# A prologue in another order for a hybrid decoder layer: gates' product, norm, keys' unit and first head's rows

### What does this kernel compute?

```python
def rmsnorm(x, w):
    return x * lax.rsqrt(jnp.mean(x * x, axis=-1, keepdims=True) + EPS) * w

def mixer(u, st, w_in, ...):                      # u = rmsnorm(x, norm_pre_mix)
    proj = jnp.einsum('btd,dc->btc', u, w_in)
    mq, mk, mv, mo, mi, mf, gq, gk, gv, gz, ga, gb = _split_cols(proj, IN_SIZES)
    li = mi + b_i                                 # the four gates: 8 columns each
    lf = jax.nn.log_sigmoid(mf + b_f)
    lg = -jnp.exp(A_log) * jax.nn.softplus(ga + dt_bias)
    beta = jax.nn.sigmoid(gb)
    ...                                           # cumulative sums of lf and lg per head,
    G = jnp.cumsum(lg, axis=1)                    # decay between tokens t and j:
    decay = jnp.where(causal, jnp.exp(G[:, :, None, :] - G[:, None, :, :]), 0.0)
    A = jnp.where(strict, beta[:, :, None, :] * kk * decay, 0.0)
```

### What does the change do?

- The gates' product goes first on TensorE, and their weights are loaded behind the first quarter of the input and split behind its first quarter's split. Head 0's first own-token unit comes behind it; the other three come behind the keys' unit GK, which now is the second of each head's units (`T_UNITS, GK` and `DONE`).
- GpSimd no longer squares and adds two quarters of the input; ScalarE squares all four and VectorE adds all four.
- The constants' table is loaded from SyncE's queue behind the first unit, not from ScalarE's at the start.
- The split of GV goes behind the scans, that of MK behind the gates' remaining rows; the exponentials `eg` and `end` go before GV's split.
- Head 0's row is spread to the 128 partitions by one product of a row of ones with `rows_b` (`first_rows`) and a copy by ScalarE (`hb`), before part 31; the other heads' rows still go through DRAM. The gates' columns go before part 34, not 36.

```diff
 OUT_ORDER = [x for h in range(H) for x in (h, H + h)]
-T_UNITS, GK, GV, MK, MV = (0, 1, 3, 4), 2, 5, 6, 7
+T_UNITS, GK, GV, MK, MV = (0, 2, 3, 4), 1, 5, 6, 7
 T0, T1, T2, T3 = T_UNITS
-DONE = [2, 4, 12, 14, 16, 24, 32, 40]
+DONE = [2, 10, 12, 14, 16, 24, 32, 40]
 TQ_AT = 18
-COLS_AT = 36
+ROWS_AT = 31
+COLS_AT = 34
 RAW_SLOTS, HI_SLOTS = 12, 2
...
 
-        a_pool = Steps(sem("a_pool"), "wgz eps sq0 ad0 ae0 sq1 ad1 ae1 zst zcs pads zcol")
-        a_act = Steps(sem("a_act"), "uh0 uh1 uh2 uh3 wgh sq2 sq3 ln r ea abs exp ln1 bexp iexp em eg end wl kh")
-        a_dve = Steps(sem("a_dve"), "clear uo0 xn0 uo1 xn1 uo2 xn2 uo3 xn3 wgl ad2 ae2 ad3 ae3 gates gb selr z0 z1 li0 li1 an lf lb sp lfv lgv bsc gsc c t8 mx ng msc rown it wlp wls ngg kh0 kh1 kh2 kh3"
+        a_pool = Steps(sem("a_pool"), "wgz eps zst zcs pads zcol")
+        a_act = Steps(sem("a_act"), "uh0 wgh uh1 uh2 uh3 sq0 sq1 sq2 sq3 ln r ea abs exp ln1 bexp eg end iexp em wl kh hb")
+        a_dve = Steps(sem("a_dve"), "clear uo0 xn0 wgl uo1 xn1 uo2 xn2 uo3 xn3 ad0 ae0 ad1 ae1 ad2 ae2 ad3 ae3 gates gb selr z0 z1 li0 li1 an lf lb sp lfv lgv bsc gsc c t8 mx ng msc rown it wlp wls ngg kh0 kh1 kh2 kh3"
                       + " gb gown egi nb bc mo cols cg0 cg1 cg2 cg3")
-        a_pe = Steps(sem("a_pe"), "gates ss cols")
+        a_pe = Steps(sem("a_pe"), "gates ss hb cols")
 
...
                 sp.dma_start(x_t[:, 4 * q:4 * q + 4, :], A["x_t"][:, 4 * q:4 * q + 4, :]).then_inc(x_in[q], 16)
-            sp.dma_start(wg_raw[:, :, :], A["w_gates"]).then_inc(gates_in, 16)
+                if q == 0:
+                    sp.dma_start(wg_raw[:, :, :], A["w_gates"]).then_inc(gates_in, 16)
             for u in range(UNITS):
...
                     sp.dma_start(raw[RAW_AT[u]][:, a:b], src[:, a:b]).then_inc(arrival(u, n)[0], 16)
+                if u == 0:
+                    sp.dma_start(cst[:, :], A["table"]).then_inc(const_in, 16)
                 if u == 1:
...
             pool.memset(eps_c[:, 1:2], 1.0).then_inc(*a_pool.step("eps"))
-            for q in (0, 1):
-
-                need(pool, (a_dve, 0, f"xn{q}"))
-                pool.tensor_tensor(four(x_t, q), four(x_t, q), four(x_t, q), ALU.mult).then_inc(*a_pool.step(f"sq{q}"))
-                for n, name in ((2, "ad"), (1, "ae")):
-                    pool.wait_ge(a_pool.sem, a_pool.done)
-                    pool.tensor_tensor(x_t[:, 4 * q:4 * q + n, :], x_t[:, 4 * q:4 * q + n, :], x_t[:, 4 * q + n:4 * q + 2 * n, :],
-                                       ALU.add).then_inc(*a_pool.step(f"{name}{q}"))
-
             need(pool, (a_pe, 0, "ss"))
...
             cached_rows(0)
-            need(pool, (a_dve, 0, "egi"), (a_act, 0, "wl"))
+            need(pool, (a_dve, 0, "egi"), (a_act, 0, "end"), (a_act, 0, "iexp"))
             pool.dma_start(rows_d, rows_b[:, :]).then_inc(rows_out, 16)
             pool.wait_ge(rows_out, 16)
-            for h in range(2):
-                broadcast_rows(h)
+            broadcast_rows(1)
             need(pool, (a_dve, 0, "cols"))
...
             act.dma_start(norms[:, :], A["norms"]).then_inc(norms_in, 16)
-            act.dma_start(cst[:, :], A["table"]).then_inc(const_in, 16)
             def runner(own, it):
...
                 ins.then_inc(*a_act.step(f"uh{q}"))
-            act.wait_ge(gates_in, 16)
-            need(act, (a_pool, 0, "wgz"))
+                if q == 0:
+                    act.wait_ge(gates_in, 16)
+                    need(act, (a_pool, 0, "wgz"))
+                    for n in range(4):
+                        ins = act.activation(wg_hi[:, :, QUAD * n:QUAD * n + H], wg_raw[:, :, H * n:H * n + H], ACT.Copy)
+                    ins.then_inc(*a_act.step("wgh"))
             for q in range(4):
-                ins = act.activation(wg_hi[:, :, QUAD * q:QUAD * q + H], wg_raw[:, :, H * q:H * q + H], ACT.Copy)
-            ins.then_inc(*a_act.step("wgh"))
-            for q in (2, 3):
                 a(f"sq{q}", four(x_t, q), four(x_t, q), ACT.Square, (a_dve, 0, f"xn{q}"), dep=False)
...
             a("ln1", lag[:, :], lag[:, :], ACT.Ln, bias=eps_c[0:GATE_ROWS, 1:2])
+            a("bexp", beta[:, 0, :], yf[:, 2, :], ACT.Exp, (a_dve, 0, "lb"))
+            a("eg", beta[:, 1, :], g_row[:, :], ACT.Exp, (a_dve, 0, "gsc"))
+            a("end", rows_b[:, B_E:B_E + 1], g_row[:, 2 * P - 1:2 * P], ACT.Exp)
             for half in range(2):
                 split_hi(act, GV, half)
-            a("bexp", beta[:, 0, :], yf[:, 2, :], ACT.Exp, (a_dve, 0, "lb"))
-            for half in range(2):
-                split_hi(act, MK, half)
             own_rows(0)
...
             a("em", src_of(6)[:, OWN0:T], m_row[:, OWN0:T], ACT.Exp, (a_dve, 0, "msc"), scale=-1.0)
-            a("eg", beta[:, 1, :], g_row[:, :], ACT.Exp, (a_dve, 0, "gsc"))
-            a("end", rows_b[:, B_E:B_E + 1], g_row[:, 2 * P - 1:2 * P], ACT.Exp)
+            for half in range(2):
+                split_hi(act, MK, half)
             a("wl", src_of(1)[:, 0:T], src_of(1)[:, 0:T], ACT.Exp, (a_dve, 0, "wls"))
...
                 split_hi(act, MV, half)
+            a("hb", bcast[:, 0, :], psum[:, 5, 0:B_W], ACT.Copy, (a_pe, 0, "hb"), dep=False)
             swish(0, "k")
...
 
-            pe.wait_ge(const_in, 16)
             def squares(q):
-                need(pe, (a_pool if q < 2 else a_dve, 0, f"ae{q}"))
+                need(pe, (a_dve, 0, f"ae{q}"))
                 return mm(psum[:, 3, 0:TU], mean, x_t[:, 4 * q, :], q == 0, q == 3)
...
                     if i == T0 and at == 0:
-                        need(pe, (ev, h - 1, "tqm"), (a_dve, 0, "uo3"))
+                        need(pe, (ev, h - 1, "tqm"))
                     for j in (2 * at, 2 * at + 1):
...
 
-            for part in range(DONE[T1]):
-                unit_part(0, part)
-
             need(pe, (a_dve, 0, "wgl"))
...
             ins.then_inc(*a_pe.step("gates"))
+            for part in range(DONE[T0]):
+                unit_part(0, part)
+            pe.wait_ge(const_in, 16)
             for q in range(4):
...
 
-            for part in range(DONE[T1], DONE[MV]):
+            def first_rows():
+
+                need(pe, (a_dve, 0, "egi"), (a_act, 0, "end"), (a_act, 0, "iexp"))
+                mm(psum[:, 5, 0:B_W], ones[0:1, :], rows_b[0:1, :]).then_inc(*a_pe.step("hb"))
+
+            for part in range(DONE[T0], DONE[MV]):
                 if part == TQ_AT:
                     transpose_own(0)
+                if part == ROWS_AT:
+                    first_rows()
                 if part == COLS_AT:
...
                 ins.then_inc(*a_dve.step(f"xn{q}"))
-            need(dve, (a_act, 0, "wgh"))
+                if q == 0:
+                    need(dve, (a_act, 0, "wgh"))
+                    for n in range(4):
+                        at = slice(QUAD * n, QUAD * n + H)
+                        ins = tt(wg_lo[:, :, at], wg_raw[:, :, H * n:H * n + H], wg_hi[:, :, at].bitcast(F32), ALU.subtract)
+                    ins.then_inc(*a_dve.step("wgl"))
             for q in range(4):
-                at = slice(QUAD * q, QUAD * q + H)
-                ins = tt(wg_lo[:, :, at], wg_raw[:, :, H * q:H * q + H], wg_hi[:, :, at].bitcast(F32), ALU.subtract)
-            ins.then_inc(*a_dve.step("wgl"))
-            for q in (2, 3):
                 need(dve, (a_act, 0, f"sq{q}"))
...
             a("gb", ts, gates[:, :], gates[:, :], bias_q[:, 0:1], None, ALU.add)
+            dve.wait_ge(const_in, 16)
             a("selr", tt, sel_r[:, :], C("sel", LO + HQ), r_all[0:LO + HQ, TU - HQ:TU], ALU.mult, dep=False)
...
             a("sp", stt, yf[:, 1, F], quad(gates, 2), 0.0, quad(lag, 2), ALU.max, ALU.add, dep=False)
-            for half in range(2):
-                split_lo(dve, GV, half)
             a("lfv", tt, yf[:, 0, F], yf[:, 0, F], valid[:, 0, :], ALU.mult)
...
             for half in range(2):
-                split_lo(dve, MK, half)
+                split_lo(dve, GV, half)
             a("wlp", ts, src_of(1)[:, 0:T - DEC], src_of(0)[:, 0:T - DEC], r_at(OWN_P - 1), None, ALU.add)
...
                 a(f"kh{n}", ts, src_of(5)[:, x:z], g_row[:, x:z], -1.0, g_row[:, z - 1:z], ALU.mult, ALU.add)
+            for half in range(2):
+                split_lo(dve, MK, half)
             a("gb", tt, rows_b[:, B_GB:B_G], g_row[:, :], yf[:, 2, :], ALU.add)
             a("gown", copy, rows_b[:, B_G:B_EG], g_row[:, OWN0:T])
-            take(0, GV)
             need(dve, (a_act, 0, "eg"))
...
             a("mo", copy, m_out[:, :], m_row[:, END_P:T:END_S - END_P])
+            take(0, GV)
 
...
 
-                dve.wait_ge(rows_in[h % 2], 16 * (h // 2 + 1))
+                if h == 0:
+                    need(dve, (a_act, 0, "hb"))
+                else:
+                    dve.wait_ge(rows_in[h % 2], 16 * ((h + 1) // 2))
                 need(dve, (g_pe, h - 1, "o"))
...
                     g(f"e{t}", stt, dec[:, s0:s0 + n], kept(B_GB + s0, n), col(t, 2), C("cap_strict")[:, s0:s0 + n], ALU.add, ALU.min, dep=False)
```

### What does the profiler show before the change?

How to read it: one execution, slowest core, us unless ns; L and a number is a source line. 1 busy time by engine, 2 the same in 40 slices (tenths; PEclk the granted TensorE clock), 3 DMA queues, 4 the chain that set the end, 5 groups by cost and what they waited for, 6 DMA issues and landing times.

```text
span 883.3 us, 11409 instructions; the slowest of 8 cores (877.1 to 883.3 us)
## 1 busy us (share of the span) xinstructions
PE 737.1 (83%) x4486; PEld 430.0 (49%) x4486; DVE 286.5 (32%) x719; ACT 220.0 (25%) x567; POOL 48.7 (6%) x110
## 2 busy tenths in 40 slices
PE   0998999999999999999999899766666666665765
PEld 0795778868777787777843333211111111111112
DVE  5685464555646455464431300000000000000002
ACT  4452452434426344442421100000000000000001
POOL 5010010100101010010100000000000000000000
PEclk9999999999999999999999899999999999999998
DMA  8999656384745736565399999999999999999993
GB/s 264 349 328 301 217 142 220 108 208 139 209 144 132 251 117 180 177 173 183 111 312 339 337 339 338 339 347 340 339 341 345 341 336 347 341 339 334 347 340 115
DMA packets 34586, 232.06 MB, mean 263 GB/s; under 512 B 4669, under 2 KB 5061, under 8 KB 7397
## 3 DMA queue, kind: packets, MB, share of 16 engines
q1 hardware_dynamic: 32869, 226.86, 76.5%
q0 software_dynamic: 1376, 3.85, 3.4%
q10 hardware_dynamic: 288, 0.61, 0.2%
HBM read 228.83 MB, written 2.49 MB: 262 GB/s over the span
## 4 chain that ended last, share of the span: by engine, by line
PE 46%; DMA 40%; DVE 6%; ACT 5%; issue 3%; SPq 0%; ACTq 0%; DVEq 0%
DMA raw<-in_w_down 29%; PE psum L835 28%; PE psum L839 7%; PE psum L841 5%; PE psum L840 5%; DMA raw<-in_w_gate_up 4%; DMA raw_states<-in_w_down 4%; ACT sg L615 2%; ACT whi L434 1%; DMA x_t<-in_x_t 1%; DMA bcast<-gate_rows 1%; DVE u_hl L1191 1%; DVE wlo L440 1%; DMA gate_rows<-rows_b 1%; DVE dec L1175 1%
## 5 line engine op out<-in xcount | busy, mean ns | idle before, releaser
L835 PE MATMUL psum<-raw,u 128*36 128x512 f32 x656 | 155.6, 605 | 69.6 <-DMA raw<-in_w_gate_up 65.5
L839 PE MATMUL psum<-u_hl,whi 128*128 128x276 f32 x512 | 163.0, 318 | 0.0
L841 PE MATMUL psum<-u_hl,wlo 128*128 128x276 f32 x512 | 148.3, 290 | 0.0
L840 PE MATMUL psum<-u_hl,whi 128*128 128x276 f32 x512 | 147.9, 289 | 0.0
L835 PEld LDWEIGHTS psum<-raw,u 128*36 128x36 f32 x656 | 34.8, 113 | 186.9 <-DMA raw<-in_w_gate_up 118.9
L839 PEld LDWEIGHTS psum<-u_hl,whi 128*128 128x128 f32 x512 | 96.3, 188 | 14.6 <-issue 11.0
L835 PE MATMUL psum<-raw,fh 128*36 128x512 f32 x304 | 73.1, 598 | 28.9 <-DMA raw<-in_w_down 28.8
L840 PEld LDWEIGHTS psum<-u_hl,whi 128*128 128x128 f32 x512 | 96.7, 189 | 0.0
L841 PEld LDWEIGHTS psum<-u_hl,wlo 128*128 128x128 f32 x512 | 96.4, 188 | 0.0
L1175 DVE TENSOR_SCALAR gu_rows<-psum,r_ffn 36x512 f32<-36x512 f32 x11 | 8.3, 757 | 246.7 <-PE psum L835 246.7
L835 PE MATMUL psum<-raw,u_own 128*39 128x512 f32 x256 | 65.5, 624 | 22.0 <-DVE u_own L1175 22.0
(11 more groups left out here) (243 smaller groups left out, 756.6 us busy)
## 6 DMA issues: line engine op xcount, KB each, us to landing
raw<-in_w_gate_up SPq DMA_DIRECT2D x82, 1024.0 KB, 33.0
raw<-in_w_in SPq DMA_DIRECT2D x64, 1024.0 KB, 9.1
raw<-in_w_down SPq DMA_DIRECT2D x37, 1024.0 KB, 33.2
raw<-in_w_out SPq DMA_DIRECT2D x16, 1024.0 KB, 6.7
raw_states<-in_w_down SPq DMA_DIRECT2D x6, 1024.0 KB, 32.7
raw_states<-in_w_gate_up SPq DMA_DIRECT2D x6, 1024.0 KB, 33.4
x_t<-in_x_t SPq DMA_DIRECT2D x4, 552.0 KB, 10.5
bcast<-gate_rows POOLq DMA_DIRECT2D x8, 202.5 KB, 6.9
```

Of the source, the lines that this page charges most:

```text
L835: return pe.matmul(out, a, b, start=start, stop=stop, skip_group_check=True)
L839: pe.matmul(out, w_high, u_hl[:, k, 0, :], start=start, stop=False)
L840: pe.matmul(out, w_high, u_hl[:, k, 1, :], start=False, stop=False)
L841: return pe.matmul(out, w_low, u_hl[:, k, 0, :], start=False, stop=stop)
```

### What were the times without the change?

| what | before |
|---|---|
| time, median of 3 runs | 888.07 us (887.19 to 940.9) |
| the profiled execution | 885.14 us |
| its span, slowest core (others 877.1 to 883.3) | 883.3 us |
| PE, PEld busy | 737.1 us (83%), 430.0 us (49%) |
| DVE, ACT, POOL busy | 286.5 us (32%), 220.0 us (25%), 48.7 us (6%) |
| DMA | 232.06 MB, mean 263 GB/s |

### What was predicted before the run?

TensorE was taken as the bound through the heads, the weights waiting for it. Gains of 2.3 us (start) and 3.1 us (row), about 5.5 us after small adjustments, gave 888.1 - 5.5 = 882.5 us, range 878.5 to 887.0.

### Faster or slower?

New time over old: 0.9914, so faster.

The changed kernel takes 879.63 us (median; 878.82 to 879.89) where the kernel before took 887.63 us beside it: ratio 0.9914, 95% interval 0.9894 to 0.9933, so 7.6 us less (5.9 to 9.4), a real gain well under 2%. Medians count every run, while ratios, and the gains in us that are taken from them, leave out runs in which the cores of one die showed a lower clock (here one of the kernel before at 940.9 us; without it its median is 887.19 us). The profiled execution took 879.89 us. The span of the slowest core went from 883.3 us (core 2) to 878.1 us (core 3).

The account below looks back on a forecast made before the run.

Parts of the forecast that it names:

- 2.3 us at the start: Start: the keys' unit begins at about 30.1 us instead of 35.0, less 2.6 us for an own-token unit moved behind it.
- 3.1 us at head 0's row: Head 0's first rows: spreading the row by a product some 10 us earlier removes VectorE's 3.1 us wait for its load.
- VectorE still gets to its additions at about 24.2: Start: VectorE reaches the additions of the input's squares at about 24.2 us, as before, then does eight (4.6 us).
- should just fit in front of TensorE: Prologue: other moves (value unit's split behind the scans, more additions on VectorE) fit without delaying TensorE.
- which I had at 2.6 us: Start: the own-token unit moved behind the keys' unit takes half of 5.29 us, perhaps less than at the cold start.
- the bound (TensorE through the heads, so that a lead stays): From 120 to 600 us TensorE is busy 458 of 480 us, so head 0's shift moves everything behind it.
- VectorE's wait for the row goes: Head 0's first rows: VectorE, free at 66.57 us, no longer waits 3.1 us for the row from DRAM.
- the rival of a loss, 890 us: Strongest way to slower: GV's low part comes late and memory takes back the earlier FFN stream, ending at 890 us.
- its condition: The loss rival's condition: GV's low part comes several us late, behind scans that wait for VectorE's longer additions.
- TensorE's remaining wait at head 0's first key product: Before head 0's first key product: of TensorE's 4.27 us wait about 1.2 us remain.
- well under 1 us: Head 0's row: the product that spreads it and the copy cost well under 1 us.

### Why was the prediction right, and why its gain was too small?

The prediction was 882.5 us, 878.5 to 887.0, from a gain of 2.3 us at the start and 3.1 us at head 0's row. Measured were 879.63 us, a gain of 7.6 us. The direction and the range held; both terms of the sum were too small, for different reasons, and two costs were not in it. That the time stayed in the range is in part luck: the start won far more than its term had, and costs that nobody had forecast took part of it back.

**The main cause.** The gain is head 0 brought forward: its first key product starts 8.6 us earlier (71.7 to 63.1 us on the mean of the cores) and the last head's values 8.3 us (439.5 to 431.2), as TensorE is the bound in all of the heads' time and a lead made in the prologue stays. It is made by three parts. The row spread by a product, put alone into the kernel before, saves 4.3 us (881.35 against 885.61, ratio 0.9951). GpSimd out of the norm alone saves 1.9 us (ratio 0.9979). Both together save 6.3 us (884.34 against 891.00, ratio 0.9929). With the new order too it is 7.7 us (883.31 on the same chip, ratio 0.9913), so beside the other two the order's own 1.4 us are not resolved. But with GpSimd out and the row still through DRAM, the order saves 5.1 us (878.34 against 883.47 on one chip). So the product and the order overlap: by the last head's values each brings about 4 us without the other (3.6 to 3.9 and 4.0) and about 2 us beside it (2.0, and 1.8 to 2.2). The order with neither of the others was not run.

**The step that failed at the start: "VectorE still gets to its additions at about 24.2".** These are the additions of the input's squares, which stand in front of the low part of the keys' unit, so they set when that unit starts. VectorE got there at 17.47 us. I had taken the splits of the input at their length in the profile before. There four splits took 1.76, 3.77, 5.11 and 1.74 us in turn on the slowest core, core 2, and the long ones were just those beside which GpSimd squared and added:

```profile
12.57 3.77 DVE L1191 SCALAR_TENSOR_TENSOR u_hl<-x_t,norms,u_hl 128x276 fp32r<-128x276 f32 x4 [1.28 <-ACT u_hl L625]
...
16.49 5.11 DVE L1191 SCALAR_TENSOR_TENSOR u_hl<-x_t,norms,u_hl 128x276 fp32r<-128x276 f32 x4
...
21.76 1.74 DVE L1191 SCALAR_TENSOR_TENSOR u_hl<-x_t,norms,u_hl 128x276 fp32r<-128x276 f32 x4
```

```profile
11.15 2.03 POOL L531 TENSOR_TENSOR x_t<-x_t 128x1104 f32<-128x1104 f32 x1 [7.43 <-DVE u_hl L1191]
13.26 2.36 POOL L534 TENSOR_TENSOR x_t<-x_t 128x552 f32<-128x552 f32 x2
16.42 2.04 POOL L531 TENSOR_TENSOR x_t<-x_t 128x1104 f32<-128x1104 f32 x1 [0.80 <-DVE u_hl L1191]
18.53 2.35 POOL L534 TENSOR_TENSOR x_t<-x_t 128x552 f32<-128x552 f32 x2
```

After, all sixteen splits took 0.496 to 0.506 us each on the slowest core; with GpSimd's part put back into the changed kernel four took 5.1 us again and the keys' unit started at 29.9 us instead of 24.0. So GpSimd's squares and additions, which read two inputs from SBUF, hold up VectorE's splits, which do so too, and the work handed to GpSimd cost VectorE 4 to 6 us (the split ended 6.0 us later with it in the changed kernel, and 4.3 us earlier without it in the kernel before). No run varied the number of inputs. The Trainium skill, GPSIMD Engine Reference, section Specifications, says that the two engines share their SBUF interfaces and that VectorE's instructions with two SBUF inputs are among those that contend; the traces here agree, with 2.27 us for the slowest such instruction beside GpSimd's work and 0.51 us without it. With 17.5 instead of 24.2 the same sum has the keys' unit at 17.5 + 4.6 + 1.2 = 23.3 us (24.45 was measured, as its weights came late) and a gain of about 9 us at the start.

**What took part of that back was not in the sum.** The step that the other moves (the value unit GV's split behind the scans, more additions on VectorE) "should just fit in front of TensorE" failed. With the unit of keys started 10.3 us earlier on the mean, head 0's units ended 5.1 us earlier. One own-token unit moved behind it, which I had at 2.6 us and which took 1.9 us at full clock; then TensorE waits 0.7 to 2.4 us, by core (1.7 on the mean), for GV's low part, as GV's weights are not there yet (ScalarE's 3.17 us of wait for them on core 3), and the row's product takes about 1 us. On two cores of the profiled execution the clock was granted at 0.66 from 36 to 46 us, right behind a wait of 2.0 us for GV, and their units ended at 61.7 and 62.9 us, the other six cores' at 58.0 to 60.0, which is 0.8 us in the mean; when the kernel was run again it was one core, behind a wait of 2.4 us. Why those cores is not settled. So the stream of weights, at its full rate there, is the next bound of the prologue: with GpSimd back and the keys' unit 5.9 us later the last head's values were only 2.6 us later.

**The row's term was mis-sized too, 3.1 us for 4.3** (2.5 to 6.1, so the time alone would not show it; the timelines do). VectorE's wait for the loaded row fell as forecast, and TensorE's from 4.3 to 0.73 us on the mean, 3.6 us; the product took 1.1 us of that back. What the sum left out is the clock behind a wait. Before, TensorE's clock was granted at 0.70 of full speed over the 8 us with the wait on core 3, at 1.2 GHz for part of them, and below full speed on all eight cores; with the product alone put in it stayed at 1.00 on all of them, and the last head's values came 3.9 us earlier where the key product came 2.2 earlier. The same product put into the kernel before without GpSimd's part brings the key product 1.7 us and the last values 3.6 us earlier, so 1.9 us come behind the wait there. In the changed kernel the product is worth less: with the row through DRAM again the last head's values come 2.0 us later, and that kernel took 878.34 us (ratio 0.9922, against 0.9914 with it, not told apart). Terms measured alone, 4.3 and 1.9 us, add up to the 6.3 us of both in the old order; taken out of the changed kernel one at a time they cost 0.7 us (the product) and 2.4 us (GpSimd out) by the ratios, whose intervals overlap.

**The new order of the units also costs each later head 0.13 us** (52.79 against 52.66 us from one head's values to the next, in all four traces with it and all four without), about 0.8 us in all, which a prediction that looks at the prologue alone can't see. The order of units serves all eight heads. What in it costs this was not isolated.

**What held:** the bound (TensorE through the heads, so that a lead stays), that VectorE's wait for the row goes, and that the rival of a loss, 890 us, would not come; but its condition did in part, as GV's low part was late by 0.7 to 2.4 us, for its weights and not for the scans. TensorE's remaining wait at head 0's first key product was 0.73 us where the forecast had 1.2, and the product cost 1.1 us of TensorE's time, not "well under 1 us".

### What carries over to other kernels?

Before costing what an engine will do once another is relieved, compare the same instruction with itself along the profile: one that takes 0.50 us in one place and over 2 us in another may be held up by another engine, and then its short length is the one to forecast with. Price a wait of TensorE with the clock behind it, which here added about 1.7 us. Where a change has several parts, take them out one at a time and also put them in one at a time: here the order was worth 1.4 us beside the product and 5.1 us without it. And after shortening a prologue, look when each unit of weights lands; here a lead of 10 us met the stream and kept 8.

### What did the runs show of the hardware that I had not expected?

- VectorE's two-input instruction of 128x276 takes 0.50 us alone and up to 2.27 us beside GpSimd's two-input instructions; the slow-down is in all three kernels with GpSimd's part (5.1 us for four in a row) and in none of the four without it (0.51 us at most).
- Waits of 2.8 to 5.1 us of TensorE in head 0's first steps went with 1.2 GHz for some us on 23 of 24 cores (the three kernels with the row through DRAM; on core 3 of the kernel before the granted clock was 0.70 over 8 us and 0.98 over the 46 us after). Waits of 0.73 us in the same place did not, on any core of the five executions with the product.
- Waits of 1.4 to 2.4 us were followed by it on some cores only: in the changed kernel on three cores of eight in one execution (two behind 2.0 us, with 0.66 over 10 us, and one behind 1.45 us, with 0.83) and on two in the other (behind 2.4 and 1.45 us), on none of the eight with the row through DRAM, whose waits for GV were 1.1 to 2.7 us.
